# A hybrid attention block: each head's relative-position bias line stored to DRAM once instead of 128 times

### What is the reference?

```python
qi = jnp.arange(BLOCK)
ci = jnp.arange(2 * BLOCK)
dist = qi[:, None] + BLOCK - ci[None, :]
in_window = (dist >= 0) & (dist < WINDOW)
bias = rel_bias.astype(jnp.float32)[t5_causal_bucket(dist)]
...
scores = jnp.where(mask[None, :, None, None], scores + bias[None, None], NEG_INF)
```

### Which lines change?

The store writes each head's line once, as 8 rows of 384 numbers (12 KB instead of 1.5 MB). The line is now written in the order of growing distance: it holds bucket(j − 127) at position j, 127 to 254, and −1e30 elsewhere. Partition p of the bias tile is read from element p of the head's line on, 256 numbers, with a step of one number from partition to partition, and so holds the columns in reversed order: column c of the tile is key 255 − c. DVE therefore reads the tile backwards (`::-1`), the keys of the block before are the columns 128 to 255 now, which moves POOL's addition, and the second loads take these columns.

```diff
--- before.py
+++ after.py
@@ -81,9 +81,10 @@
 
 def bucket_runs():
 
+
     runs = []
-    for j in range(P, 2 * P):
-        b = bucket(2 * P - 1 - j)
+    for j in range(P - 1, 2 * P - 1):
+        b = bucket(j - (P - 1))
         if runs and runs[-1][2] == b:
             runs[-1][1] = j + 1
         else:
@@ -107,7 +108,7 @@
 
 def hybrid_block(nc, xt, x, halo, w_kr, w_groups, norm_gain, w_gate_up, b_gate, rel_bias, sinks, gla_norm_gain,
                  final_norm_gain, out):
-    line_dram = nc.dram_tensor("bias_lines", (AH, P, 3 * P), F32)
+    line_dram = nc.dram_tensor("bias_lines", (AH, 3 * P), F32)
     runs = bucket_runs()
 
     with ExitStack() as ctx:
@@ -507,20 +508,19 @@
                     if q == 4:
 
                         sp.wait_ge(line_set, 2 + len(runs))
-                        sp.dma_start(line_dram.ap(), line[:].unsqueeze(1).to_broadcast((AH, P, 3 * P)))\
-                          .then_inc(line_stored, 16)
+                        sp.dma_start(line_dram.ap(), line[:]).then_inc(line_stored, 16)
                 for kt in range(0, KT, 2):
                     load_w(G_Q, kt)
                 sp.wait_ge(line_stored, 16)
                 prefix_done(sp)
 
-                def load_bias(h, cols, loaded):
-                    sp.dma_start(bias[:, h, 0:cols],
-                                 bass.AP(line_dram, h * P * 3 * P + P - 1, [[3 * P - 1, P], [1, cols]]))\
+                def load_bias(h, first, loaded):
+                    sp.dma_start(bias[:, h, first:2 * P],
+                                 bass.AP(line_dram, h * 3 * P + first, [[1, P], [1, 2 * P - first]]))\
                       .then_inc(loaded, 16)
 
                 for h in range(AH):
-                    load_bias(h, 2 * P, bias_loaded)
+                    load_bias(h, 0, bias_loaded)
                 for kt in range(0, KT, 2):
                     load_w(G_ZA, kt)
                 load_w(G_ZG, 0)
@@ -658,7 +658,7 @@
 
                 pool.wait_ge(bias_loaded, 16 * AH)
 
-                nc.gpsimd.tensor_scalar(bias[:, :, 0:P], bias[:, :, 0:P], pen[:, 0:1], None, ALU.add)\
+                nc.gpsimd.tensor_scalar(bias[:, :, P:2 * P], bias[:, :, P:2 * P], pen[:, 0:1], None, ALU.add)\
                     .then_inc(bias_ready, 1)
                 gate_over_sum(0)
                 mask_scores(0)
@@ -1239,7 +1239,7 @@
                         h = h0 + 2 * b
                         dve.wait_ge(sc_filled, 4 * t + h // 2 + 1)
                         nc.vector.tensor_tensor(probs[:, h:h + 2, :], sc[b].rearrange("p (h c) -> p h c", h=2),
-                                                bias[:, h:h + 2, :], ALU.add).then_inc(sc_drained[b], 1)
+                                                bias[:, h:h + 2, ::-1], ALU.add).then_inc(sc_drained[b], 1)
                     for b in range(2):
                         h = h0 + 2 * b
                         dve.wait_ge(sc_drained[b], 2 * t + h0 // 4 + 1)
```

### Where does the old version spend its time?

The page is one execution under the profiler, slowest core; times in us unless marked ns, Lnnn a source line. Parts: engine busy times, 40 slices in busy tenths (PEclk is TensorE's granted clock), DMA queues, the critical chain, the costliest instruction groups (busy, mean ns, idle before and its releaser), DMA issues.

```text
span 275.1 us, 4959 instructions; the slowest of 8 cores (269.4 to 275.1 us)
## 1 busy us (share of the span) xinstructions
PE 227.7 (83%) x1424; PEld 201.1 (73%) x1424; DVE 170.8 (62%) x290; ACT 148.5 (54%) x297; POOL 79.3 (29%) x140
## 2 busy tenths in 40 slices
PE   4695967898989999800399999989999999999990
PEld 4684966797978899800398899867998676788890
DVE  0642557869696989600478785454999766576423
ACT  3644754677483858100556445166694987467221
POOL 3012256949476535200152000030000124231101
PEclk9899799999999999975579999999999999999996
DMA  5989687474747445664500424755364250558011
GB/s 89 286 207 239 217 251 263 107 274 102 210 156 226 152 113 88 118 96 71 204 4 5 150 39 139 177 179 157 89 163 135 76 152 4 150 119 262 6 76 76
DMA packets 15823, 38.71 MB, mean 141 GB/s; under 512 B 3203, under 2 KB 7094, under 8 KB 15670
## 3 DMA queue, kind: packets, MB, share of 16 engines
q1 hardware_dynamic: 15798, 38.41, 51.0%
HBM read 35.78 MB, written 2.62 MB: 140 GB/s over the span
## 4 chain that ended last, share of the span: by engine, by line
PE 52%; DMA 20%; POOL 8%; SPq 6%; issue 5%; DVE 4%; ACT 3%; POOLq 0%; DVEq 0%; ACTq 0%
PE acc L1541 26%; DMA w_raw<-w_groups 11%; PE m_bank L1519 8%; DMA xt_raw<-xt 8%; POOL line L614 3%; PE m_bank L1585 2%; PE m_bank L1568 2%; SPq L455 2%; PE m_bank L1655 1%; PE sfx L1674 1%; PE m_bank L1635 1%; PE m_bank L1634 1%; POOL tot L600 1%; PE sfx L1703 1%; PE acc L1703 1%
## 5 line engine op out<-in xcount | busy, mean ns | idle before, releaser
L1541 PE MATMUL acc<-w_slot,xt_own 128*128 128x512 f32 x240 | 59.1, 397 | 1.2 <-ACT vb L939 1.2
L1541 PEld LDWEIGHTS acc<-w_slot,xt_own 128*128 128x128 f32 x240 | 44.0, 189 | 11.4 <-issue 2.5
L1519 PE MATMUL m_bank<-kw_s,x_s 128*128 128x256 f32 x336 | 46.1, 294 | 3.3 <-DVE kw_s L1113 3.2
L1519 PEld LDWEIGHTS m_bank<-kw_s,x_s 128*128 128x128 f32 x336 | 43.6, 201 | 4.8 <-issue 4.7
L414 ACT ACTIVATE w_slot<-w_raw,gain_col 128x512 fp32r<-128x512 f32 x40 | 26.4, 719 | 37.6 <-DMA w_raw<-w_groups 37.6
L424 DVE SCALAR_TENSOR_TENSOR w_slot<-w_raw,gain_col,w_slot 128x512 fp32r<-128x512 f32 x40 | 28.0, 745 | 30.1 <-ACT w_slot L414 30.0
L1465 PE MATMUL acc<-wkr,xt_s 128*128 128x272 f32 x240 | 33.2, 291 | 3.6 <-DVE xt_s L1022 2.8
L1465 PEld LDWEIGHTS acc<-wkr,xt_s 128*128 128x128 f32 x240 | 31.0, 188 | 4.8 <-issue 4.7
L573 POOL TENSOR_SCALAR ms<-ss 128x1 f32<-128x1 f32 x16 | 3.9, 243 | 74.4 <-ACT junk L711 74.1
L1484 PE MATMUL g_bank<-up_s,r_t 128*128 128x256 f32 x14 | 3.4, 327 | 21.3 <-DVE r_t L1153 21.3
L1022 DVE TENSOR_TENSOR xt_s<-xt_raw,xt_s 128x1024 fp32r<-128x1024 f32 x13 | 16.6, 1281 | 5.9 <-ACT xt_s L698 5.6
(11 more groups left out here) (204 smaller groups left out, 404.5 us busy)
## 6 DMA issues: line engine op xcount, KB each, us to landing
w_raw<-w_groups SPq DMA_DIRECT2D x28, 512.0 KB, 4.7
x_raw<-x SPq DMA_DIRECT2D x16, 512.0 KB, 7.1
xt_raw<-xt SPq DMA_DIRECT2D x14, 512.0 KB, 7.8
bias_lines<-line SPq DMA_DIRECT2D x1, 1536.0 KB
xt_raw<-xt SPq DMA_DIRECT2D x4, 256.0 KB, 6.6
bias<-bias_lines SPq DMA_DIRECT2D x8, 128.0 KB, 3.2
y<-x SPq DMA_DIRECT2D x1, 1024.0 KB, 8.6
out<-probs_t SPq DMA_DIRECT2D x2, 320.0 KB, 2.2
```

Source lines behind the costliest of these rows:

```text
L1519: last = nc.tensor.matmul(m_bank[kt // 2][:, kt % 2 * GKW:kt % 2 * GKW + GKW], x_s[:, s, a, kt * P:(kt + 1) * P], kw_s[:, w, s, :], start= ...
L1541: last = nc.tensor.matmul(acc[b][:, :], src, w_home(g)[:, w, kt, :], start=(kt == 0 and n == 0), stop=(kt == KT - 1 and n == 2))
```

### How long did it take before?

| what | value |
|---|---|
| time, median of 3 runs | 277.66 us (276.55 to 277.78) |
| profiled execution, slowest core's span (its own time: the page gives no other) | 275.1 us |
| cores, shortest to longest span | 269.4 to 275.1 us |
| PE busy | 227.7 us (83%), 1424 matmuls |
| DVE, ACT, POOL busy | 170.8, 148.5, 79.3 us |
| DMA | 38.71 MB, 51.0% of 16 engines, mean 141 GB/s |
| chain that ended last | PE 52%, DMA 20%, POOL 8%, SPq 6% |

### What was expected?

PE was taken as the bound outside a stall where the bias-line store delays w_raw loads. 275.1 − 18.97 (stall) − 2.55 (clock) = 253.6 us span, plus 2.6 from span to median = 256.2 us; range 253.0 to 262.0.

### What happened to the run time?

Run time went down by 6.1%.

The changed kernel takes **260.45 us** (median of 4 runs, 258.72 to 260.67), the kernel before 277.26 us beside it: ratio 0.9388, 95% interval 0.9339 to 0.9438. Forecast were 256.2 us in a range of 253.0 to 262.0. The kernel is faster by 16.8 us, and its time is 4.3 us above the forecast.

A forecast was written before the change was run, and what follows sets the result against it.

The forecast's parts named there:

- the two signs by which the prediction called itself wrong: PE resting over 3 us in turn 6 or 7, or the bias loads opening a new gap before q1.
- Step 1, the store: Turn 6: with 8 rows stored instead of 1024, PE's wait for r_t behind late w_raw goes, minus 18.97 us.
- Step 2, the clock: Turn 6: PE no longer rests, so its gate matmuls and 24 matmuls avoid the low clock, minus 2.55 us.
- Step 3, what is late next: The next piece's w_raw load keeps a margin of 3 us before ACT needs it: 0, between 0 and plus 3.
- Step 4, the bias loads: The 16 bias loads keep rows, bytes and queue place, only addresses change: 0, bounds −1.2 to +5.8 us.
- The upper bound of +5.8: Bias loads after the prefix: the moving part of the eight loads takes twice as long, +5.8 us.
- The sign of this step: The bias-load forecast is right if POOL's L661 starts 7 to 9 us after the first bias load.
- The rival of the hot reads: The 1 MB of bias, read from 12 KB of DRAM, moves at half speed: +5.8, 262.0 us; chance 0.05.
- Steps 5 and 6: DVE's reversed reads at L1241: 0, up to +5.5 us; POOL's reordered 32 line fills: 0, within 1.5 us either way.
- later load: A later w_raw load becomes PE's wait, up to 3 us once or in two turns: 259 to 262; chance 0.12.
- Serial reads: Eight bias loads at L518 served one after another, up to 16 × 5.8 = 93 us, 343 in all; chance 0.02.
- The sum: Core 1's span: 275.1 − 18.97 − 2.55 = 253.6 us, with core 1 staying the slowest.

The follow-up runs named there:

- store_64_copies: Kernel before, storing 64 copies of the line per head instead of 128 in one DMA, bias left out: 260.52 us, turn 6 in 18.4 us.
- store_128_partitions: Kernel before, its full store of 1024 rows read from a tile of 128 partitions instead of 8, so stored values are not the bias: 257.41 us, ratio 0.9243.
- store_in_8_pieces: Kernel before, all 128 copies and unreversed columns, stored in 8 DMAs of 16 copies each, two in each of turns 4 to 7: 255.58 us, ratio 0.9195.
- decays_in_turn_7: Changed kernel with the first two ZA w_raw loads ahead of the bias loads and DVE's own_decays moved from turn 6 to 7: 254.17 us, ratio 0.914.
- heads_apart: Changed kernel with the eight stored lines 192 KB apart in DRAM instead of 1.5 KB: 267.38 us, ratio 0.961.
- reads_pitch1: Changed kernel, bias loads reading w_groups with the same step of one number instead of the stored lines, bias left out: 258.96 us.
- copies_16: Changed kernel with 16 copies of each line stored, each block of 8 partitions reading its own copy: 259.76 us, ratio 0.9362.

### Why was the prediction right and wrong?

The direction and the main mechanism were right, the range held, and the point was 4.3 us too low: the gain was 16.8 us where about 21 were forecast. One of the two signs by which the prediction called itself wrong came true: the bias loads opened a new gap before q1, 5.53 us on core 1 where 1.25 stood. The other did not, as PE rests at most 1.17 us in turn 6 of that core.

- **Step 1, the store.** Right. PE's rest of 18.97 us is gone, loads land in 4.0 to 4.6 us, and the store was the cause (store_64_copies, store_128_partitions, store_in_8_pieces). What I read from the DMA share as half of the engines held for some 30 us fits the DMA records, in which the store's rows run for 31.0 us; that 8 partitions feed them at 50 GB/s was not in the prediction.
- **Step 2, the clock.** Right in its term (5.29 to 3.04 us). The length of the turn was mis-sized: 14.6 us instead of 13.5, so core 1 gained 20.4 us there and not 21.5. DVE's own_decays, for which PE did not wait in the kernel before, became what it waits for; decays_in_turn_7 gives back 0.8 of the 1.1 us.
- **Step 3, what is late next.** Right: no load is late in turn 6 or 7.
- **Step 4, the bias loads.** This failed. I took 0, because the nearest row was the same load with the same sizes. They take 3.6 us more (7.9 to 11.5), which gives +2.4 us at PE from v0 to q1 and, by the clock after the rest, +1.6 in the 24 matmuls after; on core 1 4.3 and 1.6. The upper bound of +5.8 held the loads (5.1 us longer on core 1) and the 4.0 us of the medians; core 1 lost 5.9. The sign of this step, L661 7 to 9 us after the first bias load, failed: 11.5. The rival of the hot reads, with a chance of 0.05, is what happened, with 4.0 of its 5.8 us; its chance was far too low, given that no row showed overlapping reads, and the term missed that a rest of PE is paid a second time at the low clock. The rule of the Trainium skill that the prediction set beside this step (*DMA: Bandwidth & Descriptors*, section Latency and other measured facts) was measured at row steps of 512 KiB and more, large powers of two. The rows here are 4 B apart, so the slow loads do not bear it out, and the rival's half speed rests on the prediction's own bound of a moving part twice as long.
- **Steps 5 and 6.** Right: L1241 still takes 682 ns with reversed columns, and turns 2 to 5 take 61.2 us, 61.5 before.
- **The rivals.** No later load became a wait in the prefix. Serial reads did not come: heads_apart, the worst of these patterns, costs 11 us more at the loads than the kernel before, not 87.
- **The sum.** 253.6 for core 1's span; measured 257.7: +1.1 in turn 6, +4.3 before q1, +1.6 after it, −2.7 from core 1's earlier start, and −0.2 elsewhere. The slowest core was another, core 5 at 259.1, which had started turn 2 at 53.0 us. That the start helps to pick the slowest core was not in my sum. The sentence "all else in the page is busy PE" hid it: PE is idle for 47.4 of core 1's 275.1 us, 19.0 of them in the stall and 15.8 before turn 2.

### What carries over to other kernels?

Here a store that replicates 8 partitions moved 50 GB/s, and for 31 us it delayed every load queued behind it. In such a case store the line once, or cut the store into pieces smaller than the loads' margin, and place it by what queues behind it. When such copies go, look at how the reads then fall on DRAM: the same bytes from a few KB were 1.5 times slower, and with regions 192 KB apart 2.4 times. And put the load that the next engine waits for ahead of the bulk that is needed later: here that took 6.0 us off the two stages from v0 to v1, where the slow reads had cost 4.0, and PE no longer waited although the bias loads stayed slow.

### What was unexpected in the hardware?

- 1 MB read as 1024 rows of 1 KB out of 12 KB of DRAM: 11.5 us against 7.9 with rows 1532 B apart; the DMA engines are fully busy (share 1.00) at 123 GB/s. With the same pattern in another tensor the cores differ within one run (7.9 to 11.2 us in reads_pitch1).
- The same reads with the heads 196,608 B apart: 18.9 us, 46 to 56 GB/s at a DMA share of 0.77 to 0.96, and SP takes 9.00 us to issue eight loads that otherwise take 4.73.
- A load whose source has three dimensions costs SP 0.74 us to issue instead of 0.59 (eight in 5.95 and 4.73 us, core 1 of copies_16 and of the changed kernel).
- Rows of 1536 B out of 8 partitions take 224 ns each in the median, out of 128 partitions 65 ns.
